# Building one-hot gate operands: one-hots of four tokens in two broadcast VectorE operations from SBUF

### What is the reference?

```python
def peer(xn, w_query, sub_keys, u_tab, v_tab):          # per chunk of tokens xc
    q = (xc @ w_query).reshape(c, 8, 2, 128)
    sc = einsum('chpd,hpkd->chpk', q, sub_keys)
    sv, si = lax.top_k(sc, 16)                          # per head, both keys
    cand = sv[:, :, 0, :, None] + sv[:, :, 1, None, :]
    cidx = si[:, :, 0, :, None] * 128 + si[:, :, 1, None, :]
    fv, fi = lax.top_k(cand.reshape(c, 8, 256), 16)
    idx = take_along_axis(cidx, fi)                     # expert = (first key, second key)
    g = softmax(fv)
    a = gelu(einsum('chkd,cd->chk', u_tab[idx], xc))
    return einsum('chk,chkd->cd', g * a, v_tab[idx])
```

### What was edited?

The gate weight of each pair is rounded once, for all tokens, into `weight_hl`, and VectorE makes `pair_t` rows 2 (high) and 3 (low) of it. Per quad VectorE compares the second key for four tokens in one operation (`same_j`) and multiplies it with both weight parts in another, which writes high and low one-hots. GpSimd makes all four first-key one-hots. PSUM and ScalarE have no part in building the operands any more; the results' PSUM ring grows from three banks to six, and all hot rings are three deep.

```diff
+HOTS = 3
-        pair_t = place("pair_t", 79424, [3, SEQ])
+        pair_t = place("pair_t", 79872, [4, SEQ])
+        weight_hl = place("weight_hl", 88064, [SEQ], F32R)
@@ tensor_program
-            rings = {..., "out": [3, 3, 0], ...}
+            rings = {..., "out": [0, 6, 0], ...}
             for quad in range(QUADS):
-                hi, hh, hl = hot_i[quad % 4], hot_high[quad % 3], hot_low[quad % 3]
+                hi, hj = hot_i[quad % HOTS], hot_j[quad % HOTS]
                 bank = claim("out", ("gates", quad), ("staged", quad))
                 pe.wait_ge(*at("hot_i", quad))
-                pe.wait_ge(*at("hot_i_last", quad))
-                pe.wait_ge(*at("hot_low", quad))
+                pe.wait_ge(*at("hot_j", quad))
                 for k in range(4):
                     o = bank[:, k * P:(k + 1) * P]
-                    T.matmul(o, hi[:, k, :], hh[:, k, :], start=True, stop=False)
-                    done = T.matmul(o, hi[:, k, :], hl[:, k, :], start=False, stop=True)
+                    T.matmul(o, hi[:, k, :], hj[:, 0, k, :], start=True, stop=False)
+                    done = T.matmul(o, hi[:, k, :], hj[:, 1, k, :], start=False, stop=True)
@@ scalar_program: turn_choices, and hots_high goes
+                A.activation(weight_hl[:, own], bank[:, 2 * P:3 * P], ACT.Copy)...
-            def hots_high(quad):
-                ...
-                    A.activation(hot_high[quad % 3], banks[quad % 3].rearrange("p (t j) -> p t j", t=4), ACT.Copy)...
@@ vector_program
+            V.tensor_tensor(pair_t[:, 3, :], pair_t[:, 2, :], weight_hl[:, :].bitcast(F32), ALU.subtract)...
+            V.tensor_copy(pair_t[:, 2, :], weight_hl[:, :].bitcast(F32))...
             def one_hots(quad):
-                V.tensor_scalar(hot_i[quad % 4][:, 3, :], table("iota"), pair_t[:, 0, tok + 3:tok + 4], None,
-                                ALU.is_equal)...
-                for k in range(4):
-                    done = V.tensor_scalar(bank[:, k * P:(k + 1) * P], table("iota"), pair_t[:, 1, tok + k:tok + k + 1],
-                                           pair_t[:, 2, tok + k:tok + k + 1], ALU.is_equal, ALU.mult)
-            def hots_low(quad):
-                    V.tensor_tensor(hot_low[quad % 3], banks[quad % 3]..., hot_high[quad % 3]..., ALU.subtract)...
+                V.tensor_tensor(same_key, table("iota").unsqueeze(1).to_broadcast([P, 4, KEYS]),
+                                pair_t[:, 1, tok].unsqueeze(2).to_broadcast([P, 4, KEYS]), ALU.is_equal)...
+                if quad >= HOTS:
+                    dve.wait_ge(*at("gates", quad - HOTS))
+                dve.wait_ge(*now("same_key"))
+                V.tensor_tensor(hot_j[quad % HOTS], same_key.unsqueeze(1).to_broadcast([P, 2, 4, KEYS]),
+                                pair_t[:, 2:4, tok].unsqueeze(3).to_broadcast([P, 2, 4, KEYS]), ALU.mult)...
             for quad in range(QUADS):
-                one_hots(quad + 3)
-                hots_low(quad + 2)
+                one_hots(quad + 2)
@@ pool_program: one_hots
-                if quad >= 4:
-                    pool.wait_ge(*at("gates", quad - 4))
-                for k in range(3):
+                if quad >= HOTS:
+                    pool.wait_ge(*at("gates", quad - HOTS))
+                for k in range(4):
                     done = G.tensor_scalar(hot_i[quad % HOTS][:, k, :], table("iota"),
                                            pair_t[:, 0, tok + k:tok + k + 1], None, ALU.is_equal)
```

More of the change, by code:

```diff
@@ L268, in build @@
         staged = [place(f"staged_{n}", 24576 + n * 16384, [KEYS, GATE_T])[:, :, :] for n in range(2)]
-        hot_i, hot_high, hot_low = (
-            [place(f"{name}_{n}", 57344 + (k + n) * 2048, [4, KEYS], F32R)[:, :, :] for n in range(depth)]
-            for name, k, depth in (("hot_i", 0, 4), ("hot_j_high", 4, 3), ("hot_j_low", 7, 3)))
+        hot_i = [place(f"hot_i_{n}", 57344 + n * 2048, [4, KEYS], F32R)[:, :, :] for n in range(HOTS)]
+        hot_j = [place(f"hot_j_{n}", 63488 + n * 4096, [2, 4, KEYS], F32R)[:, :, :, :] for n in range(HOTS)]
+        same_j = [place(f"same_j_{n}", 75776 + n * 2048, [4, KEYS])[:, :, :] for n in range(2)]
         gate_in = [place(f"gate_in_{n}", 24576 + n * 8192, [GATE_CHUNKS, J * GATE_T])[:, :, :] for n in range(2)]
@@ L363, in tensor_program @@
             freed = [None] * 8
-            rings = {"all": [0, 8, 0], "attn": [0, 6, 0], "fill": [6, 2, 0], "out": [3, 3, 0], "hidden": [6, 2, 0]}
+            rings = {"all": [0, 8, 0], "attn": [0, 6, 0], "fill": [6, 2, 0], "out": [0, 6, 0], "hidden": [6, 2, 0]}
             taken = [0]
@@ L672, in tensor_program @@
                 next(steps)
-            for b in range(3):
-                led.homes["hot_bank", b] = freed[b]
-                freed[b] = ("hot_low", QUADS - 3 + (b - QUADS) % 3)
             for quad in range(QUADS):
-                hi, hh, hl = hot_i[quad % 4], hot_high[quad % 3], hot_low[quad % 3]
+                hi, hj = hot_i[quad % HOTS], hot_j[quad % HOTS]
                 bank = claim("out", ("gates", quad), ("staged", quad))
                 pe.wait_ge(*at("hot_i", quad))
-                pe.wait_ge(*at("hot_i_last", quad))
-                pe.wait_ge(*at("hot_low", quad))
+                pe.wait_ge(*at("hot_j", quad))
                 for k in range(4):
                     o = bank[:, k * P:(k + 1) * P]
-                    T.matmul(o, hi[:, k, :], hh[:, k, :], start=True, stop=False)
-                    done = T.matmul(o, hi[:, k, :], hl[:, k, :], start=False, stop=True)
+                    T.matmul(o, hi[:, k, :], hj[:, 0, k, :], start=True, stop=False)
+                    done = T.matmul(o, hi[:, k, :], hj[:, 1, k, :], start=False, stop=True)
                 done.then_inc(*up("banks_filled", "gates", quad))
@@ L1064, in turn_choices @@
                     expert_gelu(*left.pop(0))
-                A.activation(pair_t[:, :, tile * P:(tile + 1) * P],
-                             filled("pair", tile)[:, 0:3 * P].rearrange("p (k t) -> p k t", k=3), ACT.Copy).then_inc(
-                    *up("pair_t", "pair_t", tile))
+                own = slice(tile * P, (tile + 1) * P)
+                bank = filled("pair", tile)
+                A.activation(pair_t[:, 0:3, own], bank[:, 0:3 * P].rearrange("p (k t) -> p k t", k=3),
+                             ACT.Copy).then_inc(*up("pair_t"))
+                A.activation(weight_hl[:, own], bank[:, 2 * P:3 * P], ACT.Copy).then_inc(*up("pair_t", "pair_t", tile))
             for tile in range(TILES):
@@ L1096, in scalar_program @@
             steps, stepped = hidden_steps(), 0
-            hots_high(0)
-            hots_high(1)
             for _ in range(2 * CHUNKS):
@@ L1101, in scalar_program @@
             for quad in range(QUADS):
-                hots_high(quad + 2)
                 chunk, t0 = divmod(4 * quad, GATE_T)
@@ L1654, in vector_program @@
             early_splits(LATE_BANKS)
+            dve.wait_ge(*at("pair_t", TILES - 1))
+            dve.wait_ge(*now("choices"))
+            V.tensor_tensor(pair_t[:, 3, :], pair_t[:, 2, :], weight_hl[:, :].bitcast(F32), ALU.subtract).then_inc(
+                *up("choices"))
+            dve.wait_ge(*now("choices"))
+            V.tensor_copy(pair_t[:, 2, :], weight_hl[:, :].bitcast(F32)).then_inc(*up("choices"))
+            dve.wait_ge(*now("choices"))
             def one_hots(quad):
@@ L1660, in one_hots @@
                     return
-                tok = 4 * quad
-                dve.wait_ge(*at("pair_t", TILES - 1))
-                dve.wait_ge(*now("choices"))
-                if quad >= 4:
-                    dve.wait_ge(*at("gates", quad - 4))
-                V.tensor_scalar(hot_i[quad % 4][:, 3, :], table("iota"), pair_t[:, 0, tok + 3:tok + 4], None,
[L1667 to L1672, removed]
-                for k in range(4):
-                    done = V.tensor_scalar(bank[:, k * P:(k + 1) * P], table("iota"), pair_t[:, 1, tok + k:tok + k + 1],
-                                           pair_t[:, 2, tok + k:tok + k + 1], ALU.is_equal, ALU.mult)
-                done.then_inc(*up("hot_j", "hot_j", quad))
-            def hots_low(quad):
[L1679 to L1683, removed]
+                tok = slice(4 * quad, 4 * quad + 4)
+                same_key = same_j[quad % 2]
+                V.tensor_tensor(same_key, table("iota").unsqueeze(1).to_broadcast([P, 4, KEYS]),
+                                pair_t[:, 1, tok].unsqueeze(2).to_broadcast([P, 4, KEYS]), ALU.is_equal).then_inc(
+                    *up("same_key"))
+                if quad >= HOTS:
+                    dve.wait_ge(*at("gates", quad - HOTS))
+                dve.wait_ge(*now("same_key"))
+                V.tensor_tensor(hot_j[quad % HOTS], same_key.unsqueeze(1).to_broadcast([P, 2, 4, KEYS]),
+                                pair_t[:, 2:4, tok].unsqueeze(3).to_broadcast([P, 2, 4, KEYS]), ALU.mult).then_inc(
+                    *up("hot_j", "hot_j", quad))
```

(13 more changed lines are left out.)

### Where does the old version spend its time?

How to read it: one execution, slowest core, us unless ns; L and a number is a source line. 1 busy time by engine, 2 the same in 40 slices (tenths; PEclk the granted TensorE clock), 3 DMA queues, 4 the chain that set the end, 5 groups by cost and what they waited for, 6 DMA issues and landing times.

```text
span 2739.1 us, 29826 instructions
## 1 busy us (share of the span) xinstructions
PE 2603.9 (95%) x12036; PEld 2138.1 (78%) x12036; DVE 1560.9 (57%) x2812; ACT 1012.3 (37%) x1209; POOL 459.5 (17%) x463
## 2 busy tenths in 40 slices
PE   6989999989999999999999999999998977899998
PEld 5748878878888788888888888888886856688887
DVE  3564447997789896455455545545665273433234
ACT  3553333333477776322222222222224343422222
POOL 1000113334577775000000000000001001100000
PEclk9999999999999999999999999999998977899999
DMA  3102322234444445444444444444542210222222
GB/s 132 43 27 88 121 108 77 87 129 139 139 185 189 184 177 195 147 139 138 140 152 148 158 146 148 139 143 149 199 146 70 93 47 24 78 100 93 94 106 77
DMA packets 106648, 335.01 MB, mean 122 GB/s; under 512 B 5264, under 2 KB 70928, under 8 KB 72976
## 3 DMA queue, kind: packets, MB, share of 16 engines
q1 hardware_dynamic: 31536, 225.46, 23.4%
q10 hardware_dynamic: 74976, 107.65, 11.2%
HBM read 279.61 MB, written 53.48 MB: 122 GB/s over the span
## 4 chain that ended last, share of the span: by engine, by line
PE 83%; DVE 12%; ACT 3%; issue 1%; POOL 0%; DMA 0%; ACTq 0%; DVEq 0%
PE bank L378 25%; PE bank L380 25%; PE bank L379 25%; PE bank L685 2%; PE bank L684 2%; DVE low L1363 1%; ACT high L863 1%; DVE top_i L1575 1%; DVE key_score L1577 1%; PE bank L530 1%; DVE top_i L1581 1%; PE bank L398 1%; DVE bank L1674 1%; DVE top_v L1579 1%; ACT staged L1108 1%
## 5 line engine op out<-in xcount | busy, mean ns | idle before, releaser
L1363 DVE TENSOR_TENSOR low<-raw,high 128x2048 fp32r<-128x2048 f32 x185 | 424.3, 2296 | 619.9 <-ACT high L863 619.9
L378 PE MATMUL bank<-xt_high,high 128*128 128x512 f32 x1736 | 693.8, 400 | 13.5 <-POOL xt_low L2026 10.3
L380 PE MATMUL bank<-xt_high,low 128*128 128x512 f32 x1736 | 681.0, 392 | 0.0
L379 PE MATMUL bank<-xt_low,high 128*128 128x512 f32 x1736 | 680.6, 392 | 0.0
L863 ACT ACTIVATE high<-raw 128x2048 fp32r<-128x2048 f32 x211 | 403.0, 1912 | 549.6 <-DMA raw<-in_v_experts 233.6
L378 PEld LDWEIGHTS bank<-xt_high,high 128*128 128x128 f32 x1736 | 329.3, 190 | 89.4 <-issue 26.8
L380 PE MATMUL bank<-high,weight_low 128*128 128x512 f32 x1024 | 398.3, 389 | 0.0
L378 PE MATMUL bank<-high,weight_high 128*128 128x512 f32 x1024 | 398.3, 389 | 0.0
L379 PE MATMUL bank<-low,weight_high 128*128 128x512 f32 x1024 | 398.3, 389 | 0.0
L380 PEld LDWEIGHTS bank<-xt_high,low 128*128 128x128 f32 x1736 | 328.5, 189 | 70.8
L379 PEld LDWEIGHTS bank<-xt_low,high 128*128 128x128 f32 x1736 | 329.3, 190 | 62.5 <-issue 0.2
(11 more groups left out here) (231 smaller groups left out, 3001.9 us busy)
## 6 DMA issues: line engine op xcount, KB each, us to landing
raw<-in_weights SPq DMA_DIRECT2D x83, 1024.0 KB, 4.7
raw<-in_u_tiles SPq DMA_DIRECT2D x64, 1024.0 KB, 4.9
raw<-in_v_experts SPq DMA_DIRECT2D x64, 1024.0 KB, 4.7
expert_gates<-staged ACTq DMA_DIRECT2D x16, 2048.0 KB, 6.5
gate_in<-expert_gates ACTq DMA_DIRECT2D x32, 1024.0 KB, 6.0
spilled_hidden<-hidden ACTq DMA_DIRECT2D x17, 1024.0 KB, 8.5
hidden<-spilled_hidden ACTq DMA_DIRECT2D x17, 1024.0 KB, 4.8
resid<-in_x SPq DMA_DIRECT2D x4, 512.0 KB, 6.4
```

Source lines behind the costliest of these rows:

```text
L378: T.matmul(o, l[0], r[0], start=first, stop=False)
L379: T.matmul(o, l[0], r[1], start=False, stop=False)
L380: return T.matmul(o, l[1], r[0], start=False, stop=last)
L1363: V.tensor_tensor(low_items[n % RING][:, :], raw_items[n % RING][:, :], high_items[n % RING][:, :].bitcast(F32), ALU.subtract).then_inc(*u ...
```

### What were the times without the change?

| what | value |
|---|---|
| measured time | 2741.34 us (2740.53 to 2748.3) |
| the profiled execution | 2740.8 us, span 2739.1 us, granted clock 0.973 |
| busy over the span | PE 2603.9 us (95%), DVE 1560.9 (57%), ACT 1012.3 (37%), POOL 459.5 (17%) |
| chain that ended last | PE 83%, DVE 12%, ACT 3%, issue 1% |
| stretch 850 to 960 us | PE busy 103.03 us, DVE 97.44, ACT 81.39, POOL 85.96, clock 0.98 |

### What happened to the run time?

Change in run time: +5.7%.

The changed kernel takes 2898.95 us (median of 4 runs, 2897.01 to 2901.29) where the one before takes 2742.27 us: the ratio is 1.0568, with a 95% interval of 1.0549 to 1.0586. That is 157 us more; 2916 us had been predicted.

A forecast was written before the change was run, and what follows sets the result against it. GpSimd was to replace TensorE as the stage's limit: 128 quads at 3.74 us, 479 us, plus 36 us for splits, make 515 us where 338 were, +177 us. Forecast 2916 us, 8 in 10 between 2845 and 2980.

The forecast's parts named there:

- The mechanism: One-hot stage: VectorE operations with both inputs in SBUF and GpSimd operations exclude each other; about 0.17 us of an operation overlaps.
- The sum: One-hot stage: 128 quads at 3.74 us, 479 us, plus 36 us for splits, giving 515 us where 338 were.
- own work and splits: GpSimd in the one-hot stage: 128 quads at 2.36 us plus 36 us for some 17 splits, 338 us.
- the blocking term: One-hot stage: VectorE's comparison 0.57 and multiplication 1.15 us, less 0.34 overlapped, stop GpSimd 1.38 us a quad.
- the 0.34 us a quad: One-hot stage: the part of VectorE's 1.72 us a quad taken to overlap with GpSimd's work.
- The way to the other side: One-hot stage: short operations do not block, GpSimd's 338 us keeps the old pace, ending at 2741 us; within 0.3%: 0.04.
- the 17.5 us of TensorE's idle time: One-hot stage: TensorE's idle time in 320 us, about all that lighter VectorE and ScalarE work could win.

### Why was the prediction right?

**The cause.** The change turned VectorE's work in the one-hot stage into tensor_tensors that read both inputs from SBUF, and in the traces GpSimd's one-hot comparisons stand still while such an operation runs. GpSimd, whose own work had risen from 1.8 to 2.4 us a quad, was stopped for about 1.3 us more in every quad and set the pace, 3.9 us where a quad had taken 2.65. The number that shows it: with one input of each of the two operations in PSUM, and the operations, their counts, their durations (690 and 1225 ns against 683 and 1226) and the hot rings as in the changed kernel, the time fell from 2898.95 to 2734.91 us, and the mean of GpSimd's one-hot comparison, in the middle of the stage, from 1001 to 669 ns. So neither GpSimd's fourth comparison nor the shorter hot rings cost the 157 us, and the results' ring does not either: with it alone put back to three banks the kernel took 2903.99 us (one run).

**The mechanism was read from two rows of the trace before.** A 2.29 us comparison on VectorE had taken 6.58 us beside a GpSimd operation, and a 605 ns one-hot on GpSimd up to 2723 ns beside a weight split, a VectorE subtraction with both inputs in SBUF. The first happened ahead of the one-hot stage, the second at 17 splits in it. The change made the second happen in each of 128 quads. The Trainium skill, page SBUF — State Buffer, section Who interferes with whom, says that a VectorE instruction with two SBUF inputs contends with a GpSimd instruction that reads SBUF, and one with at most one SBUF input, outside the two-port modes, does not. This case's traces agree with both halves: means of 1001 and 669 ns. The trace before had the second half too: VectorE's subtraction for the low part has one input in PSUM and one in SBUF, and of the 123 GpSimd one-hots that overlapped it, but neither a split nor VectorE's own first-key one-hot, none took over 610 ns.

**The sum.** It put GpSimd's time in the stage at 515 us: 302 for its own comparisons, 36 for the weight splits and 177 for blocking by the two operations. The trace shows 501.0. With one input of each operation in PSUM its comparisons started over 335.6 us, so own work and splits, put at 338, were right; the blocking is the difference to the changed kernel's 500.4, 165 us, a little under 177. The stage grew by 155.8 us where 177 had been forecast; the old stage was 337.5 us long. The stage grew less than GpSimd's sum by what was left over: 14 us of oversizing in GpSimd's time, and the rest at the edges, where the stage of matmuls (493.3 us) is shorter than GpSimd's busy time, since GpSimd works ahead. One slip: 2741 and 177 make 2918, and the 2916 us stated is 2 us lower.

**Two errors inside the blocking term cancelled in part.** VectorE's operations were longer than scaled: 683 and 1226 ns, 1.91 us together, where 0.57 and 1.15 had been estimated from 2.29 us for 2048 elements. From 683, 1226 and 2292 ns for 512, 1024 and 2048 elements I estimate some 1.05 ns an element and 0.15 us that does not shrink with the size. Against that, more of them overlapped with GpSimd than the 0.34 us a quad that had been subtracted: of 1.91 us, 165 / 128 = 1.29 us blocked, so 0.62 us did not. With the comparison alone reading two SBUF inputs (2763.75 us) only 0.23 of its 0.69 us blocked. That the total came out within 12 us of the 177 is therefore partly luck.

**The way to the other side was priced but did not occur.** It had said that operations this short do not block each other and that the time stays at 2741 us. The first half is refuted by the 1.29 us a quad. The time without blocking is what the kernel with operands in PSUM shows, 2734.91 us, so the price was about right: without blocking GpSimd's four comparisons a quad just keep TensorE's pace (GpSimd had 1.8 us of idle time in 300). What the change brings without the blocking is then visible as well, 0.43% less than before (interval 0.28% to 0.57%; its slowest of 7 runs is below the fastest of 10 before), within the 17.5 us of TensorE's idle time that the prediction had named as about all there was to win. What it comes from is not shown: TensorE's idle time before the one-hot matmuls was 15.2 us from 740 to 1070 us, against 19.0 in the kernel before, which is a part of it.

**TensorE's clock had no part of its own.** Its granted clock fell to about 0.85 in the stage, after gaps had opened in its work, and was 1.00 again from 850 to 960 us in the kernel with operands in PSUM. GpSimd had 0.1 us of idle time in the whole changed stage, so nothing that TensorE did slower held it up. Moving one comparison in four back to VectorE gave 2837.95 us, with GpSimd again hardly idle (1.3 us in 300): less load helps, but the blocking alone still kept GpSimd the limit.

Left open: why with three comparisons on GpSimd the blocking was somewhat larger than expected. That kernel's one-hots took 438 us; scaling the unblocked comparisons from 335.6 us, of which 36 are splits, gives 300 x 3/4 + 36 = 261, so about 1.4 us a quad was blocked instead of 1.29. VectorE's extra one-hot there lasts 308 ns and has one SBUF tensor and one scalar column of SBUF as inputs. Whether it blocks too was not measured by itself. The kernel before gives a bound: there VectorE made the same one-hot, and the 36 GpSimd comparisons that overlapped it, but neither a subtraction nor a split, took up to 700 ns where 602 is usual. That is up to 0.1 us a quad, about the size of what is open.

### What carries over to other kernels?

Before VectorE work is gathered into fewer, wider tensor_tensors, look at what GpSimd does at that time and where the inputs lie: here two SBUF inputs beside a busy GpSimd added to GpSimd's time 2.1 us of a 2.29 us operation, 1.29 of two back to back of 1.91 us, and 0.23 of a lone one of 0.69, while the same operations with one input in PSUM cost it nothing that shows and took VectorE no longer. Where PSUM banks are free, a temporary that VectorE writes and reads back may be better put there (here it was worth 164 us), even though "no PSUM" looks simpler. And an engine's load per round must be compared with the round: GpSimd went from 1.8 to 2.4 us of a 2.65 us round, which left it no room for any stall.

### What did the runs show of the hardware that was not expected?

- Blocking is not the whole of a VectorE operation. A lone 0.69 us comparison lengthened GpSimd's stream by 0.23 us, multiplication and comparison together (1.91 us) by 1.29 us. In both cases some 0.45 to 0.62 us stayed free. The trace of the changed kernel shows of what it is made: a GpSimd one-hot that is under way when VectorE begins ends after its usual 0.60 us, and the next, held one ends 0.39 us (median; never less than 0.38) after VectorE's last operation, so that some 0.2 of its 0.60 us were done before. Why that part is not held is not shown. The Trainium skill, page SBUF — State Buffer, section Summary: rules for kernel authors, has, for this pairing, the second one to issue fully blocked until the first finishes. The held one-hots agree, but for that part: one that started 0.2 us after a VectorE operation waited for its end, and for the operation directly behind it too.
- VectorE hardly waited, though it was often the second. Its two operations had medians of 683 and 1226 ns beside a GpSimd that was never idle, and 690 and 1225 ns without the contention; the multiplication's mean rose by 0.03 us only (1257 against 1225). The loss fell almost entirely on GpSimd. Beside a single GpSimd operation of 4.73 us, in the kernel before, it was VectorE that lost 4.3 us. There GpSimd had started 0.3 us earlier and had most of its work ahead of it; whether the order or the length decides was not separated by a run.
